# Who splits the retention and output weights: GpSimd into two buffers, or ScalarE and VectorE into four

## What was changed

The retention and output units are no longer split by GpSimd. ScalarE makes their high parts into the four `hi4` buffers and VectorE the low parts into `lo4` over the ring slot, as the PEER part does already; the new semaphore `lows_done` counts the low parts from the first retention half on. The reload of a ring slot in these stages waits for TensorE and no longer for the split. The calls are woven into the programs of ScalarE and VectorE by hand, four or eight halves ahead.

```diff
...
@@ -358,9 +361,13 @@
             for s in range(1, NW):
                 sp.dma_start(x_raw[:, 4 * s:4 * s + 4, :], x_t[s]).then_inc(x_landed[s], 16)
                 sp.dma_start(wslot[s], w_units[s]).then_inc(w_landed[s], 16)
-            with sp.Fori(1, U_PQ // NW + 1) as r:
+            with sp.Fori(1, U_QK // NW + 1) as r:
                 for s in range(NW):
                     sp.wait_ge(halves_split, 2 * (NW * r + s + 1 - NW))
+                    sp.dma_start(wslot[s], w_units[NW * r + s]).then_inc(w_landed[s], 16)
+            with sp.Fori(U_QK // NW + 1, U_PQ // NW + 1) as r:
+                for s in range(NW):
+                    sp.wait_ge(halves_done, 2 * (NW * r + s + 1 - NW))
                     sp.dma_start(wslot[s], w_units[NW * r + s]).then_inc(w_landed[s], 16)
 
             def load_v(c, s):
...
@@ -504,24 +511,52 @@
                 for p in range(2):
                     lru(2 * r + p, p)
             lru(HEADS - 2, 0, False)
+
+            def mix_high_half(i, j=0):
+
+                slot = j % 8
+                act.wait_ge(halves_done, H_SPLIT + (i + j - 3 if not isinstance(i, int) or i + j >= 4 else
+                                                    -1 if i + j == 0 else 0))
+                half = slot % 2
+                if half == 0:
+                    act.wait_ge(w_landed[slot // 2], 2 * (i + j - slot) + 16 * (U_QK // NW + 1))
+                used = HALF // 2 if half and isinstance(i, int) and i + j >= H_STREAM - H_SPLIT else HALF
+                act.activation(hi4[:, slot % 4, 0:used], wslot[slot // 2][:, half * HALF:half * HALF + used], ACT.Copy
+                               ).then_inc(hi_done, 1)
+
+            for i in range(4):
+                mix_high_half(0, i)
             lru(HEADS - 1, 1, False)
+            for i in range(4, 8):
+                mix_high_half(0, i)
 
             act.wait_ge(zeros_set, 1)
             for n in range(16):
                 act.dma_start(gate_z[n], zeros.rearrange("p (a t) -> p a t", a=1).broadcast_to([P, 8, 2 * P])
                               ).then_inc(zero_done, 16)
-            with act.Fori(0, HEADS - 1) as h:
+
+            def norm_sd(h):
                 act.wait_ge(var_ready, h + 1)
                 act.activation(sd, sd, ACT.Sqrt).then_inc(sd_ready, 1)
+
+            with act.Fori(0, HEADS // 2 - 1) as r:
+                for p in range(2):
+                    for j in range(4):
+                        mix_high_half(8 * r + 8, 4 * p + j)
+                    norm_sd(2 * r + p)
+            for j in range(4):
+                mix_high_half(MIX, j)
+            norm_sd(HEADS - 2)
 
             act.wait_ge(halves_done, 2 * U_OUT)
             for n in range(HEADS):
                 act.activation(src_high[:, HEADS + n, :], lru_mix[:, n, :], ACT.Copy).then_inc(mix_high, 1)
-            act.wait_ge(var_ready, HEADS)
-            act.activation(sd, sd, ACT.Sqrt).then_inc(sd_ready, 1)
+            norm_sd(HEADS - 1)
             for h in range(HEADS):
                 act.wait_ge(ret_tr, h + 1)
                 act.activation(src_high[:, h, :], bank(4 + h % 3), ACT.Copy).then_inc(mix_high, 1)
+                if h % 2:
+                    mix_high_half(MIX, 4 + h // 2)
             for c in range(4):
                 act.dma_start(h_tok[:, :, c * COLS:(c + 1) * COLS], x_tok[:, :, c * COLS:(c + 1) * COLS]
                               ).then_inc(tok_landed if c else tok_landed0, 16)
...
@@ -549,8 +584,8 @@
                 if x < Q_HALVES or x % 8 < 6:
                     high(x, x % 8, 16 * (U_PQ // NW + x // 8 + 1))
 
-            for x in range(4):
-                stream_high(x)
+            for i in range(MIX + 8, H_STREAM - H_SPLIT + 4):
+                mix_high_half(i - i % 8, i % 8)
             act.wait_ge(var_ready, HEADS + 1)
             act.activation(sd, sd, ACT.Sqrt).then_inc(sd_ready, 1)
 
...
@@ -676,7 +711,7 @@
             pool.memset(zeros, 0.0).then_inc(zeros_set, 1)
             for s in range(NW):
                 split_unit(0, s)
-            with pool.Fori(1, U_PQ // NW) as r:
+            with pool.Fori(1, U_QK // NW) as r:
                 for s in range(NW):
                     split_unit(r, s)
 
...
@@ -885,7 +920,21 @@
                 lru(2 * r - 1, 1)
                 conv(2 * r + 1, 1)
                 lru(2 * r, 0)
+
+            def mix_low(i, j=0, used=HALF):
+
+                slot = j % 8
+                half = slot % 2
+                cols = slice(half * HALF, half * HALF + used)
+                dve.wait_ge(hi_done, i + j + 1)
+                dve.tensor_tensor(lo4[:, slot // 2, half, 0:used], wslot[slot // 2][:, cols],
+                                  hi4[:, slot % 4, 0:used].bitcast(F32), ALU.subtract).then_inc(lows_done, 1)
+
+            mix_low(0)
+            mix_low(0, 1)
             lru(HEADS - 1, 1)
+            mix_low(0, 2)
+            mix_low(0, 3)
 
 
             def rotate(src, dst, done):
...
@@ -935,17 +984,29 @@
 
             dve.wait_ge(decay_landed, 16)
             rotate_q(0, 0)
+            mix_low(0, 4)
+            mix_low(0, 5)
             rotate_k(0, 0)
+            mix_low(0, 6)
+            mix_low(0, 7)
             rotate_q(1, 1)
             mask(0)
+            mix_low(8, 0)
+            mix_low(8, 1)
             rotate_k(1, 1)
+            mix_low(8, 2)
+            mix_low(8, 3)
             group_norm(0, 0)
             with dve.Fori(1, HEADS // 2) as r:
                 for p in range(2):
                     h = 2 * r + p
                     mask(h - 1)
                     rotate_q(h, p)
+                    mix_low(8 * r + (0 if p == 0 else 8), 4 if p == 0 else 0)
+                    mix_low(8 * r + (0 if p == 0 else 8), 5 if p == 0 else 1)
                     rotate_k(h, p)
+                    mix_low(8 * r + (0 if p == 0 else 8), 6 if p == 0 else 2)
+                    mix_low(8 * r + (0 if p == 0 else 8), 7 if p == 0 else 3)
                     group_norm(h - 1, 1 - p)
             mask(HEADS - 1)
 
...
@@ -958,23 +1019,30 @@
                 dve.wait_ge(mix_high, HEADS + h + 1)
                 dve.tensor_tensor(src_low[:, h, :], bank(4 + h % 3), src_high[:, h, :].bitcast(F32),
                                   ALU.subtract).then_inc(mix_split, 1)
+                if h % 2:
+                    mix_low(MIX, 4 + h // 2)
 
 
             def add_mix(c):
+                for j in range(3):
+                    mix_low(MIX + 8 * c + 8, j, HALF // 2 if c == 3 and j % 2 else HALF)
                 for t in range(TT):
                     dve.wait_ge(mix_bank_done, TT * c + t + 1)
-                    cols = h_tok[:, t, bass.ds(c * COLS, COLS)]
+                    cols = h_tok[:, t, c * COLS:(c + 1) * COLS]
                     dve.scalar_tensor_tensor(out=cols, in0=cols, scalar=ALPHA, in1=bank(t), op0=ALU.mult,
                                              op1=ALU.add).then_inc(mix_added, 1)
+                if c < 3:
+                    mix_low(MIX + 8 * c + 8, 3)
                 dve.drain()
                 for t in range(TT):
-                    cols = h_tok[:, t, bass.ds(c * COLS, COLS)]
-                    dve.bn_stats(stats[:, t, bass.ds(c, 1), :].rearrange("p a s -> p (a s)"), cols)
+                    dve.bn_stats(stats[:, t, c, :], h_tok[:, t, c * COLS:(c + 1) * COLS])
 
             dve.wait_ge(tok_landed0, 16)
             add_mix(0)
             dve.wait_ge(tok_landed, 16 * 3)
-            with dve.Fori(1, 4) as c:
+            for c in range(1, 4):
+                for j in range(4, 8):
+                    mix_low(MIX + 8 * c, j)
                 add_mix(c)
             dve.drain()
             for t in range(TT):
...
@@ -993,9 +1061,9 @@
             def low(n, slot, used=HALF):
                 half = slot % 2
                 cols = slice(half * HALF, half * HALF + used)
-                dve.wait_ge(hi_done, n + 1)
+                dve.wait_ge(hi_done, H_STREAM - H_SPLIT + n + 1)
                 dve.tensor_tensor(lo4[:, slot // 2, half, 0:used], wslot[slot // 2][:, cols],
-                                  hi4[:, slot % 4, 0:used].bitcast(F32), ALU.subtract).then_inc(halves_split, 1)
+                                  hi4[:, slot % 4, 0:used].bitcast(F32), ALU.subtract).then_inc(lows_done, 1)
 
             def stream_low(x):
                 if x < Q_HALVES:
...
@@ -1004,8 +1072,8 @@
                     low(split_count((x - Q_HALVES) // 8, x % 8), x % 8)
 
             for k in range(KT):
-                if k % 5 == 0:
-                    stream_low(k // 5)
+                if k == 15:
+                    stream_low(3)
                 dve.wait_ge(h_copied, k + 1)
                 if k >= FULL_K:
                     dve.tensor_copy(src_full[:, k - FULL_K, :], raw_h[:, k % 8, :]).then_inc(h_split, 1)
...
@@ -1290,15 +1358,20 @@
         def _(pe):
 
 
-            def stationary_unit(dst, u, ready=None):
+            def stationary_unit(dst, u, place=None):
 
                 for half in range(2):
```

(37 more changed lines are left out.)

## The computation

```python
def reference(x, positions, w_in, w_out, ..., w_pq, sub_keys, peer_u, peer_v, ln2_g, ln2_b):
    proj = h @ w_in[l]
    q, k, v, g, xr, gr = jnp.split(proj, [R, 2 * R, 3 * R, 4 * R, 4 * R + L], axis=-1)
    y_ret = retention(q, k, v, g, positions)      # rotary q, k; decayed block-causal scores; group norm; silu gate
    y_lru = rglru(xr, gr, conv_w[l], conv_b[l], ...)
    mix = jnp.concatenate([y_ret, y_lru], axis=-1) @ w_out[l]
    h = layer_norm(DN_ALPHA * h + mix, ln1_g[l], ln1_b[l])
    h = layer_norm(DN_ALPHA * h + peer(h, w_pq[l], sub_keys[l], peer_u[l], peer_v[l]), ln2_g[l], ln2_b[l])
```

## Baseline

| | |
|---|---|
| median of 3 runs | 3044.52 us (3034.69 to 3048.0) |
| profiled execution | 3053.85 us, span 3052.1 us, granted clock 0.98 |
| TensorE (PE) busy | 2885.9 us, 95% of the span |
| VectorE (DVE) busy | 2101.2 us, 69% |
| GpSimd (POOL) busy | 1733.7 us, 57% |
| ScalarE (ACT) busy | 711.4 us, 23% |
| splits by GpSimd | 138.2 us (high) and 316.2 us (low), 128 halves each |
| DMA | 861.42 MB, 282 GB/s over the span |

### One profiled run, no edit

How to read it: one execution, slowest core, us unless ns; L and a number is a source line. 1 busy time by engine, 2 the same in 40 slices (tenths; PEclk the granted TensorE clock), 3 DMA queues, 4 the chain that set the end, 5 groups by cost and what they waited for, 6 DMA issues and landing times.

```text
span 3052.1 us, 35450 instructions
## 1 busy us (share of the span) xinstructions
PE 2885.9 (95%) x12704; PEld 2311.8 (76%) x12704; DVE 2101.2 (69%) x2897; ACT 711.4 (23%) x888; POOL 1733.7 (57%) x1029
## 2 busy tenths in 40 slices
PE   7999999999899999999999999999998999999996
PEld 6887777778767888888888888888875666666664
DVE  6006754431468887788788888888577788778778
ACT  1003410010222222222222222223232323222221
POOL 5666654546224367888888888888154333333330
PEclk9999999999999999999999999999998999999998
DMA  5222272242159898999999999999898999999996
GB/s 215 97 88 97 96 270 97 79 166 96 63 209 375 341 364 312 333 332 327 334 331 345 347 343 339 336 346 343 341 349 347 400 358 361 360 400 355 369 378 253
DMA packets 231967, 861.42 MB, mean 282 GB/s; under 512 B 56272, under 2 KB 135248, under 8 KB 138960
## 3 DMA queue, kind: packets, MB, share of 16 engines
q0 software_dynamic: 96256, 402.90, 36.1%
q1 hardware_dynamic: 88944, 400.58, 34.9%
q10 hardware_dynamic: 46688, 57.03, 5.3%
HBM read 809.97 MB, written 50.46 MB: 282 GB/s over the span
## 4 chain that ended last, share of the span: by engine, by line
PE 40%; POOL 17%; issue 15%; DVE 10%; DMA 9%; DVEq 5%; ACTq 2%; ACT 1%; SPq 0%; POOLq 0%
POOL gate_d L706 10%; DMA ring<-peer_v 4%; PE psum L1322 3%; PE psum L1324 3%; PE psum L1323 3%; PE psum L1302 3%; POOL ring L686 3%; PE psum L1304 3%; PE psum L1303 3%; DMA work<-products,work 2%; DVE lo L997 2%; DVE vg L1127 2%; POOL big L686 2%; PE psum L1548 2%; PE psum L1458 2%
## 5 line engine op out<-in xcount | busy, mean ns | idle before, releaser
L545 ACT ACTIVATE hi<-ring 128x1024 fp32r<-128x1024 f32 (+1 forms) x416 | 422.3, 1038 | 1264.2 <-PE psum L1516 512.2
L706 POOL DMA_INDIRECT gate_d<-work x256 | 565.5, 2209 | 79.6 <-issue 77.7
L997 DVE TENSOR_TENSOR lo<-ring,hi 128x1024 fp32r<-128x1024 f32 (+1 forms) x416 | 498.2, 1203 | 132.1 <-ACT hi L545 112.7
L1514 PE MATMUL psum<-src_high,hi 128*128 128x384 f32 x1536 | 527.9, 344 | 31.5 <-DVE lo L997 31.5
L1515 PE MATMUL psum<-src_low,hi 128*128 128x384 f32 x1536 | 515.7, 336 | 0.0
L1516 PE MATMUL psum<-src_high,lo 128*128 128x384 f32 x1536 | 515.4, 336 | 0.0
L686 POOL DMA_INDIRECT ring<-peer_v,work x128 | 180.0, 1406 | 362.2 <-DVE vg L1127 288.7
L1550 PE MATMUL psum<-hi,ab_high 128*128 128x512 f32 x768 | 321.3, 418 | 53.7 <-DVE lo L997 51.9
L1507 PE MATMUL psum<-big,ring 128*128 128x384 f32 x1024 | 335.4, 486 | 0.0
L673 POOL TENSOR_TENSOR w_low<-ring,w_high 128x1024 fp32r<-128x1024 f32 x128 | 316.2, 2470 | 18.9 <-issue 0.2
L1514 PEld LDWEIGHTS psum<-src_high,hi 128*128 128x128 f32 x1536 | 289.9, 189 | 46.1 <-DVE lo L997 40.9
(11 more groups left out here) (239 smaller groups left out, 4736.7 us busy)
## 6 DMA issues: line engine op xcount, KB each, us to landing
ring<-u_units SPq DMA_DIRECT2D x128, 1024.0 KB, 7.5
ring<-peer_v SPq DMA_DIRECT2D x128, 1024.0 KB, 8.7
ring<-w_units SPq DMA_DIRECT2D x79, 1024.0 KB, 4.8
products<-mid ACTq DMA_DIRECT2D x32, 768.0 KB, 12.6
gate_d<-big ACTq DMA_DIRECT2D x16, 1024.0 KB, 13.4
big<-gate_d SPq DMA_DIRECT2D x24, 512.0 KB, 9.1
big<-products SPq DMA_DIRECT2D x24, 512.0 KB, 11.0
vg<-x_tok ACTq DMA_DIRECT2D x4, 1024.0 KB, 11.5
```

What stands on the lines that cost most here:

```text
L545: act.activation(hi4[:, slot % 4, 0:used], wslot[slot // 2][:, half * HALF:half * HALF + used], ACT.Copy).then_inc(hi_done, 1)
L706: pool.indirect_dma_start(gate_d, bass.IndirectOffsetOnAxis(st_s[side][:, j:j + 1], 0), val_s[side][:, j:j + 1], None, compute_op=ALU.add) ...
L997: dve.tensor_tensor(lo4[:, slot // 2, half, 0:used], wslot[slot // 2][:, cols], hi4[:, slot % 4, 0:used].bitcast(F32), ALU.subtract).then_ ...
L1514: pe.matmul(dst, wh, src_high[:, kt, P:SEQ], start=(kt == 0), stop=False)
```

## Timing with the edit

The kernel now needs 0.61% more time.

The changed kernel takes 3065.19 us (median of 5 runs, 3060.26 to 3071.77) beside 3044.52 us of the kernel before (5 runs, 3034.69 to 3056.36). The ratio is 1.0061, with a 95% interval from 1.0042 to 1.0080: slower by 0.6%, some 13 to 24 us.

A forecast was written before the change was run, and what follows sets the result against it. TensorE was taken to bound the stages the change touches. The terms 24 - 4.7 + 8 - 2.9 gave about +24 us, so 3068 us was forecast, with 3052 to 3086 as the range.

The forecast's parts named there:

- The main cause: Retention stage: ScalarE's high parts stand behind its zero-fill issue, so the third head starts 56 us after instead of 32, +24 us.
- That GpSimd's splits bounded nothing: Settled retention head: TensorE busy 26.75 of 27 us, GpSimd only 14, so taking GpSimd's splits away buys little by itself.
- The length of the block: ScalarE's issue of the 16 zero-fill transfers, 404.0 to about 456.6 us in the kernel before, taken as 52.6 us.
- The splits around the block: Around the zero-fill issue: own high part before it, the next one and its low part add 3.3 us.
- The start of the retention stage: First low parts wait for VectorE's LRU work, the next two for its last block: about 8 us more.
- What is given back: The later 5.9 us wait shrinks by 4.7 us; after the layer norm three low parts leave the chain, -2.9 us.
- The remark: Strongest way to the other side: fill's issue not holding ScalarE, VectorE running without GpSimd beside it, kernel about 3036 us.

## Review

### Why the prediction was right, and where its terms were off

The forecast was 3068 us, slower by 24 us; measured were 3065 us, 20.7 us slower in the median. The cause was the one forecast; single terms were off, in both directions.

**The main cause** is ScalarE's program order. Its high parts stand behind the issue of 16 zero-fill transfers of 1 MB, which holds ScalarE for 49.3 us (418.4 to 467.8 us). Eight halves are split by then; TensorE uses them up and waits 21.7 us for the ninth. With nothing changed but the issue (one transfer behind each of 16 high parts) the changed kernel took 3044.71 us, 0.9984 of the kernel before (0.9956 to 1.0012), and the wait was gone. With the same transfers at the same moment issued by GpSimd it took 3040.2 us, 0.9974 of the kernel before (0.9953 to 0.9995). That second run also rules out the strongest rival, that the fill's traffic delays the weights: the DMA engines moved 356 GB/s, beside 367, and the long wait was gone. In the changed kernel itself ScalarE made four high parts in a row as soon as it was free, so their weights were there.

**That GpSimd's splits bounded nothing** was right. TensorE is busy 26.75 us of 27 in a settled head with either splitter, and before the change it never waited for a split in this stage. So taking 234 us of work off GpSimd could give back nothing, while 67 us more of ScalarE and 54 us more of VectorE went into engines whose order matters.

**The length of the block** was the term that missed most. It was taken as 52.6 us, from the kernel before; it was 49.3 us. The step that failed is to carry the length over: the issue goes at the pace of the traffic, and the changed kernel, which reloads a ring slot only when TensorE is done with it, moved less beside the fill. During the block (404.0 to 456.6 and 418.4 to 467.8 us) the kernel before moved 18.68 MB, 4.19 MB of them weights, and the changed one 17.46 MB, 3.15 MB of them weights:

```profile
DMA packets 14913, 18.68 MB, mean 355 GB/s; under 512 B 278, under 2 KB 14399, under 8 KB 14399
```
```profile
DMA packets 14603, 17.46 MB, mean 353 GB/s; under 512 B 256, under 2 KB 14218, under 8 KB 14218
```

The splits around the block were taken as 3.3 us and took 2.7 us. So from the end of the first head to the start of the third it was 52.0 us instead of the forecast 56, where the kernel before had 32.

**The start of the retention stage** was forecast at about 8 us, for waits for the first low parts, without a working. The first head ended at 418.4 us, against 410 us: 8.4 us. The waits are only 5.5 us of it, 1.8 us for the first low part and 3.8 us for the third, which stands behind VectorE's last LRU block. The rest, some 3 us, is not a wait: the granted clock was 0.93 from 392 to 418 us, against 1.00 before. With the low parts moved ahead of that block the second wait went, the clock in that stretch was 1.00, and TensorE reached the layer norm 5.4 us earlier. So the number was right in part by luck. Together with the block, the third head was forecast 32 us late and was 28.4 us late.

**What is given back** was forecast at 4.7 us (TensorE's wait for a mask that stood behind the late square root; again without a working) and 2.9 us (three low parts that leave the chain behind the layer norm). Measured: 5.3 us between the third head's start and its scores' mask, in which the wait fell from 5.9 to 0.25 us, and 3.0 us between the transposes and the end of the queries. That second stretch took 212.0 to 213.6 us in four traces with the new splitters and 215.1 and 215.2 us in two with the old, so 1.5 to 3.2 us were given back.

**Two terms were missing**: the slower clock at the start of the stage, above, and 1.0 us at the last head, where two low parts (2.36 us) now stand in front of the group norm that the last mask follows, while the rotation ahead of them is 1.4 us shorter.

The sum of the measured terms is 28.4 - 5.3 + 1.0 - 3.0 = 21.1 us, beside the forecast's 24; the block and the splits around it are 4 us less, the other terms together 1 us more.

**The remark** that the kernel would take about 3036 us, 0.9972 of the kernel before, if the fill did not hold ScalarE came out in its number: 0.9974 with GpSimd issuing. Its reason, that VectorE would run without GpSimd beside it, did not: the kernel before, its halves still split by GpSimd, reached 0.9972 once its fill was spread.

**What the change is worth without the clash**: with the fill spread in both kernels, the changed one comes to the layer norm 8.7 us later (812.3 against 803.6 us) and ends the queries 5.5 us later (1024.3 against 1018.8 us). With GpSimd issuing the fill it is 7.1 and 5.5 us. So no gain was hidden under the block, only a smaller loss, most of it at the start. The medians, 3044.71 and 3043.47 us, do not contradict that, but their intervals are too wide to show it.

### What to carry to other kernels

Before a task is moved to another engine, read that engine's whole program around the place, its DMA issues too: an engine that looks 25% busy can be unable to act for 49 us, and the "issue" idle in front of its next instruction tells it. Work that feeds the bounding engine wants no long run of large transfers ahead of it in the same queue: spread the transfers, or let an engine issue them that has nothing to do. Then compare fixed points of the program in both traces. At the end of the LRU, ahead of the change, the six traces lay within 1 us of each other, so close behind a change such points settle differences of some 2 us, which the medians of a 3,000 us kernel don't; over the PEER part two traces drifted apart by 15 us.

### What the runs showed of the hardware

An issue of a 1 MB transfer took ScalarE 0.54 to 0.64 us where the transfers stood at least 5 us apart, and 3.1 us on average (49.34 us for 16) where they stood one behind the other, at 367 GB/s of traffic. Three in a row, 23 us behind the end of the group before them, took 3.8 to 4.1 us together. A pace of 3.1 us for 1.05 MB beside weight loads is that of the data, so the engine was held by the queue and not by the work of issuing. The Trainium skill, "Perfetto Trace Analysis", section 'What "DMA-bound" means', says that solid DMA slices on the issuing engine's track are descriptor generation and not data movement. Here generation alone does not account for their length, since the same transfers issue in a fifth of the time once they are spread. The Trainium skill, "DMA: Bandwidth & Descriptors", section "Rules for kernel authors", says that spreading transfers over issuing engines brings no bandwidth and saves only issue time; the run with GpSimd as issuer agrees (356 GB/s beside 367, and ScalarE free). GpSimd issued 15 of the transfers in 13.35 us and the sixteenth 44.6 us later.

A wait of TensorE cost more than its length where the clock fell with it. From 392 to 418 us the granted clock was 1.00 with no wait in the stretch, in the kernel before and with the low parts moved ahead, and 0.93 in the changed kernel, with a wait of 3.8 us. Moving the low parts ahead brought the start of the fill 5.6 us forward, 1.9 us more than that wait.

VectorE's operation with both inputs in SBUF ran faster once GpSimd's splits were gone, and the one with an input in PSUM did not. The lines give ns, least, median and most; first the kernel before, the rotation's sum and then its first product, whose input is in PSUM:

```profile
L896 DVE TENSOR_TENSOR work<-work x16: 692/2077/2396, 412.5 to 610.3; 128x512 f32<-128x512 f32 x16
```
```profile
L892 DVE TENSOR_TENSOR work<-psum,mid x16: 680/692/692, 410.3 to 608.1; 128x512 f32<-128x512 f32 x16
```

and the sum in the changed kernel:

```profile
L945 DVE TENSOR_TENSOR work<-work x16: 691/692/694, 408.7 to 633.5; 128x512 f32<-128x512 f32 x16
```

The median falls from 2077 to 692 ns. The Trainium skill, "SBUF — State Buffer", section "SBUF: two separate sides", says that a VectorE operation with two SBUF inputs and a GpSimd operation that reads SBUF share a port pair under an exclusive lock, the later one waiting for the other to end. The trace agrees: the sum that starts at 610.31 us finds a GpSimd subtraction of 2.35 us under way until 611.85 us and ends at 612.39 us. As an estimate from the two medians, 1.4 of the 2.08 us are waiting. It bought little here: TensorE's wait for the first mask fell from 3.6 to 2.2 us, which the long wait behind it took up, and at the last head the two low parts took more than the 1.4 us.
